# A decoder block with product-key experts: each pick fetched by two gathers of 4096-byte rows instead of one of 8192-byte rows

### What is the reference?

```python
def peer_ffn(h, w_pq, sub_keys, u_emb, v_emb):
    # 8 heads, 128*128 experts, 16 picks for each head and token; u_emb, v_emb: (16384, 1024)
    qry = (xb @ w_pq).reshape(t, PEER_HEADS, 2, PEER_HALF)
    sc = jnp.einsum('thpd,hpnd->thpn', qry, sub_keys)
    v1, i1 = lax.top_k(sc[:, :, 0], kk)
    v2, i2 = lax.top_k(sc[:, :, 1], kk)
    ...
    top_s, pos = lax.top_k(cand, kk)
    eid = jnp.take_along_axis(cid, pos, axis=-1)
    gate = jax.nn.softmax(top_s, axis=-1)
    u = u_emb[eid]
    act = jax.nn.gelu(jnp.einsum('thkd,td->thk', u, xb), approximate=False)
    vv = v_emb[eid]
    return jnp.einsum('thk,thkd->td', (gate * act).astype(xb.dtype), vv)

x = x + gt_f * peer_ffn(h, ...)      # gt_f: a slice of silu(c) @ w_ada + b_ada
return rmsnorm(x, norm_final_g)
```

### What does the change do?

The table of 16384 rows of 8192 bytes becomes two tables of 16384 rows of 4096 bytes. A pick is two gathers with the same ids, first the up rows into the first half of the slot, then the down rows into the second half, each with its own semaphore; VectorE waits for the first, TensorE for the second. Slots, their number and their release are unchanged. The six semaphores of the two row norms become three that count to 2, in the same places.

```diff
-def build(nc, own_in, ..., tables, experts, out):
+def build(nc, own_in, ..., tables, experts_up, experts_down, out):
...
-        gathered = [sem(f"gathered{s}") for s in range(RING)]
+        up_gathered = [sem(f"up_gathered{s}") for s in range(RING)]
+        down_gathered = [sem(f"down_gathered{s}") for s in range(RING)]
...
-        def gather_landed(e, j):
-            e.wait_ge(gathered[j % RING], 16 * (j // RING + 1))
+        def gather_landed(e, of, j):
+            e.wait_ge(of[j % RING], 16 * (j // RING + 1))
...
                 pool.wait_ge(*used(n - RING))
-                pool.indirect_dma_start(out=unit(n)[:], out_offset=None, in_=experts,
+                pool.indirect_dma_start(out=unit(n)[:, 0:D], out_offset=None, in_=experts_up,
                                         in_offset=bass.IndirectOffsetOnAxis(ap=eid[:, j:j + 1], axis=0)
-                                        ).then_inc(gathered[j % RING], 16)
+                                        ).then_inc(up_gathered[j % RING], 16)
+                pool.indirect_dma_start(out=unit(n)[:, D:UNIT], out_offset=None, in_=experts_down,
+                                        in_offset=bass.IndirectOffsetOnAxis(ap=eid[:, j:j + 1], axis=0)
+                                        ).then_inc(down_gathered[j % RING], 16)
...
             # VectorE
-                gather_landed(e, j)
+                gather_landed(e, up_gathered, j)
...
             # TensorE
-                gather_landed(e, j)
+                gather_landed(e, down_gathered, j)
...
-            sum_quarters(x2_squares, x2_sums)
+            sum_quarters(2)
...
-        "experts": np.concatenate([u_emb[0], v_emb[0]], axis=1),
+        "experts_up": u_emb[0],
+        "experts_down": v_emb[0],
```

More of the change, by code:

```diff
@@ L88, with build @@
 KIWI = ATT_D + ATT_H
-def build(nc, own_in, xT, stream, gate_whole, gate_halves, keys_in, rows_in, cols_in, kiwi_in, tables, experts, out):
+def build(nc, own_in, xT, stream, gate_whole, gate_halves, keys_in, rows_in, cols_in, kiwi_in, tables, experts_up, experts_down, out):
     with ExitStack() as ctx:
@@ L267, in build @@
         ret_ready, retT_ready, retT_copied = sem("ret_ready"), sem("retT_ready"), sem("retT_copied")
-        x1_squares, x1_sums, x1_root = sem("x1_squares"), sem("x1_sums"), sem("x1_root")
+        row_squares, row_sums, row_root = sem("row_squares"), sem("row_sums"), sem("row_root")
         hf_ready, hfT_ready, hfT_copied = sem("hf_ready"), sem("hfT_ready"), sem("hfT_copied")
@@ L277, in build @@
         dot_ready, gelu_ready, lhs_ready = sem("dot_ready"), sem("gelu_ready"), sem("lhs_ready")
-        x2_squares, x2_sums, x2_root = sem("x2_squares"), sem("x2_sums"), sem("x2_root")
         out_ready, stored = sem("out_ready"), sem("stored")
-        def gather_landed(e, j):
-            e.wait_ge(gathered[j % RING], 16 * (j // RING + 1))
+        def gather_landed(e, of, j):
+            e.wait_ge(of[j % RING], 16 * (j // RING + 1))
         block = ctx.enter_context(nc.Block())
@@ L408, in _ @@
             copy(mixT[:, 4:8, :], ps[:, RETT, 0:P].rearrange("p (r t) -> p r t", r=4), retT_copied)
-            e.wait_ge(x1_sums, 1)
-            e.activation(rs[:], ps[:, SUMS, 0:1], ACT.Sqrt, bias=eps[:]).then_inc(x1_root, 1)
+            e.wait_ge(row_sums, 1)
+            e.activation(rs[:], ps[:, SUMS, 0:1], ACT.Sqrt, bias=eps[:]).then_inc(row_root, 1)
             e.wait_ge(hfT_ready, 1)
@@ L433, in _ @@
             e.preload_act_table(ACT.Sqrt)
-            e.wait_ge(x2_sums, 1)
-            e.activation(rs[:], ps[:, SUMS, 0:1], ACT.Sqrt, bias=eps[:]).then_inc(x2_root, 1)
+            e.wait_ge(row_sums, 2)
+            e.activation(rs[:], ps[:, SUMS, 0:1], ACT.Sqrt, bias=eps[:]).then_inc(row_root, 1)
             e.wait_ge(out_ready, 2)
@@ L630, in _ @@
             e.wait_ge(*made(("out", 0)))
-            add_and_square(ps[:, MIXED, 0:DQ], mod[:, GT_M, :], x_own[:], x1[:], x1_squares)
-            e.wait_ge(x1_root, 1)
+            add_and_square(ps[:, MIXED, 0:DQ], mod[:, GT_M, :], x_own[:], x1[:], row_squares)
+            e.wait_ge(row_root, 1)
             link(e.reciprocal(rs[:], rs[:]))
@@ L725, in _ @@
             e.wait_ge(gate_ready, 1)
-            add_and_square(ps[:, MOD[GT_F], 0:DQ], expert_sum, x1[:], hf[:], x2_squares)
-            e.wait_ge(x2_root, 1)
+            add_and_square(ps[:, MOD[GT_F], 0:DQ], expert_sum, x1[:], hf[:], row_squares)
+            e.wait_ge(row_root, 2)
             link(e.reciprocal(rs[:], rs[:]))
@@ L992, in _, with sum_quarters @@
                     last.then_inc(units_used, 1)
[L994 to L998, removed]
+            def sum_quarters(count):
+                e.wait_ge(row_squares, count)
+                e.matmul(ps[:, SUMS, 0:1], same_token[:], ss[:], start=True, stop=True).then_inc(row_sums, 1)
+            sum_quarters(1)
             e.wait_ge(hf_ready, 1)
@@ L1133 @@
     nc = bacc.Bacc("TRN2", target_bir_lowering=False, num_devices=1)
-    names = ("own_in", "xT", "stream", "gate_whole", "gate_halves", "keys_in", "rows_in", "cols_in", "kiwi_in", "tables", "experts")
+    names = ("own_in", "xT", "stream", "gate_whole", "gate_halves", "keys_in", "rows_in", "cols_in", "kiwi_in", "tables", "experts_up",
+             "experts_down")
     args = [nc.dram_tensor(n, maps[0][n].shape, F32, kind="ExternalInput").ap() for n in names]
```

### What does the profiler show before the change?

How to read it: one execution, slowest core, us unless ns; L and a number is a source line. 1 busy time by engine, 2 the same in 40 slices (tenths; PEclk the granted TensorE clock), 3 DMA queues, 4 the chain that set the end, 5 groups by cost and what they waited for, 6 DMA issues and landing times.

```text
span 282.6 us, 3592 instructions; the slowest of 8 cores (280.5 to 282.6 us)
## 1 busy us (share of the span) xinstructions
PE 170.9 (60%) x1423; PEld 80.7 (29%) x1423; DVE 136.6 (48%) x354; ACT 38.1 (13%) x93; POOL 40.2 (14%) x47
## 2 busy tenths in 40 slices
PE   2893596997699999996367522417433343343353
PEld 2651164444343446554143101201000000000021
DVE  4023023059980698925020940899455445445532
ACT  2430040000100401024012001221000000000020
POOL 3000000000000000000000474207535234000000
PEclk9999577899689999999959655755555555555557
DMA  6999999999999999999999999999999999999960
GB/s 146 318 332 351 334 337 346 329 355 343 344 335 325 313 339 354 336 340 336 342 340 349 339 349 343 300 341 347 339 341 343 334 344 339 347 332 355 329 228 19
DMA packets 13424, 91.22 MB, mean 323 GB/s; under 512 B 1664, under 2 KB 2064, under 8 KB 2656
## 3 DMA queue, kind: packets, MB, share of 16 engines
q1 hardware_dynamic: 7632, 52.70, 54.7%
q0 software_dynamic: 5344, 36.00, 37.6%
q10 hardware_dynamic: 432, 2.29, 3.1%
HBM read 90.86 MB, written 0.13 MB: 322 GB/s over the span
## 4 chain that ended last, share of the span: by engine, by line
DMA 72%; PE 8%; another core or an unknown queue 7%; DVE 5%; issue 3%; POOL 2%; ACT 1%; SPq 1%; DVEq 0%
DMA ring<-stream 47%; DMA ring<-experts,eid 25%; POOL ring L319 2%; PE ps L1047 1%; PE ps L768 1%; PE ps L810 1%; PE ps L828 1%; DVE shared L715 1%; ACT shared L335 1%; PE ps L873 1%; PE ps L757 1%; SPq L297 1%; PE ps L1032 1%; PE ps L1019 0%
## 5 line engine op out<-in xcount | busy, mean ns | idle before, releaser
L1047 PE MATMUL ps<-ring,lhs 128*32 128x256 f32 x256 | 34.6, 631 | 59.9 <-DVE lhs L706 58.2
L319 POOL DMA_INDIRECT ring<-experts,eid x32 | 34.7, 1086 | 195.8 <-DVE eid L667 155.8
L820 PE MATMUL ps<-ring,h 128*128 128x512 f32 x128 | 60.1, 627 | 0.0
L715 DVE CUSTOM_DVE_ANT_0 shared<-ring,shared 128x1024 f32<-128x1024 f32 x32 | 39.2, 1226 | 39.4 <-DMA ring<-experts,eid 39.3
L820 PEld LDWEIGHTS ps<-ring,h 128*128 128x128 f32 x128 | 25.3, 202 | 31.0 <-issue 31.0
L1047 PEld LDWEIGHTS ps<-ring,lhs 128*32 128x32 f32 x256 | 7.6, 141 | 86.3 <-issue 86.3
L516 DVE CUSTOM_DVE_ANT_0 ring<-ring,c_row 128x1024 f32<-128x1024 f32 x24 | 27.7, 1222 | 0.0
L335 ACT ACTIVATE shared<-ps 128x512 f32<-128x512 f32 (+1 forms) x16 | 7.8, 516 | 72.0 <-PE ps L828 25.6
L432 ACT ACTIVATE gelus<-dots 128x1 f32<-128x1 f32 x32 | 6.5, 203 | 80.1 <-DVE dots L715 77.9
L757 PE MATMUL ps<-ring,c_col 128*32 128x256 f32 x128 | 10.9, 477 | 7.8 <-DMA ring<-stream 7.8
L1019 PE MATMUL ps<-ring,hfT 128*32 128x256 f32 x128 | 10.6, 471 | 5.2 <-DMA ring<-stream 5.2
(11 more groups left out here) (205 smaller groups left out, 167.1 us busy)
## 6 DMA issues: line engine op xcount, KB each, us to landing
ring<-stream SPq DMA_DIRECT2D x50, 1024.0 KB, 12.5
ring<-gate_whole POOLq DMA_DIRECT2D x3, 512.0 KB, 35.8
h<-xT ACTq DMA_DIRECT2D x1, 1152.0 KB, 8.6
h<-keys_in ACTq DMA_DIRECT2D x1, 1024.0 KB, 11.9
ring<-experts,eid POOLq DMA_INDIRECT x32, 34.3
ring<-gate_halves POOLq DMA_DIRECT2D x2, 256.0 KB, 35.9
kiwi<-kiwi_in POOLq DMA_DIRECT2D x1, 288.0 KB, 10.7
tab<-tables SPq DMA_DIRECT2D x1, 192.0 KB, 10.1
```

What stands on the lines that cost most here:

```text
L319: pool.indirect_dma_start(out=unit(n)[:], out_offset=None, in_=experts, in_offset=bass.IndirectOffsetOnAxis(ap=eid[:, j:j + 1], axis=0)).t ...
L715: e.tensor_tensor_reduce(u_prod, unit(n)[:, 0:D], h_spread, 1.0, 0.0, ALU.mult, ALU.add, dots[:, j:j + 1]).then_inc(dot_ready, 1)
L820: last = e.matmul(ps[:, banks[c], :], h[:, k, P * c:P * c + P], block_w, start=(k == 0), stop=(k == KC - 1))
L1047: last = e.matmul(ps[quarter(dq), EXPERTS, 0:DQ], lhs[j % LHS_RING][:], unit(n)[:, first:first + DQ], start=(j == 0), stop=(j == N_GATHERS ...
```

### How fast was the old version?

| | |
|---|---|
| time, median of 3 runs | 286.19 us (285.23 to 286.2) |
| the profiled execution | 284.69 us, span of its slowest core 282.6 us |
| span of all cores | 280.5 to 282.6 us |
| busy, share of the span | PE 60%, DVE 48%, ACT 13%, POOL 14% |
| read from HBM | 90.86 MB a core, mean 322 GB/s over the span |
| packets of the software queue (GpSimd) | 5344, 36.00 MB |
| chain of waits that ended last | DMA 72%, PE 8%, DVE 5%, POOL 2% |

### What happened to the run time?

New time over old: 1.0309, so slower.

| | before | after |
|---|---|---|
| time, median (4 runs each) | 285.88 us (285.23 to 286.2) | 294.3 us (293.46 to 296.46) |
| ratio, 95% interval | | 1.0309 (1.0281 to 1.0337) |
| spans of the cores, profiled execution | 280.5 to 282.6 us | 285.9 to 292.5 us |
| packets of GpSimd's queue, MB | 5344, 36.00 | 9952, 36.00 |

A forecast was written before the change was run, and what follows sets the result against it. The prediction took DMA transfers at 342 GB/s to bound the expert stage. A 1.2 us gain at the end, against a small loss at most from smaller packets, gave 285.1 us, range 283.2 to 288.4.

The forecast's parts named there:

- transfers bound the stage: Expert stage, 240 to 260 us: DMA engines busy at 0.99 moving 342 GB/s, while TensorE and VectorE idle half the time.
- The memory and not the packet sets 342 GB/s, a small loss at most: Gathers with half-size packets: with all eight cores reading, memory was expected to set the rate, with a small loss at most.
- The rival that the prediction priced: Gathers at 331 instead of 342 GB/s by fixed packet cost: 3.3 us more, 288.3 us in all; slower had chance 0.24.
- nothing else in the transfers changes: Gather transfers: the prediction said only that the bytes do not change and nothing is fetched earlier in steady state.
- The gain at the end: Last pick: up rows land 1.5 us ahead of down rows, so the last dot starts earlier; counted as 1.2 us gained.
- this limit: End of the kernel: the tail's blocks, landing in 273 to 274 us, might hold back the 1.5 us.
- Two issues of about 2.2 us for a pick stay under the transfer's 3.07 us: GpSimd in the expert stage: 32 added issues, two of 0.94 us and a gap per pick, stay off the path.

### Why was the prediction wrong: the bytes stayed, but their packets and their places did not?

The main cause: the kernel is bound by its transfers in the expert stage, and the change made the same 33.55 MB of gathers take longer, in two parts. With the two gathers of 4096-byte rows out of two tables the kernel took 2.5% longer than before on one chip (3.1% on another). With both halves as neighbours in one table, still by two gathers of 4096 bytes, it took 1.1% longer (0.7 to 1.5%): that is the price of small packets, with the doubled issues in it. With the two halves 64 MB apart in one table it took 2.85% longer (2.45 to 3.25%): the rest, 1.4 to 1.8%, is the price of the place. With 32 tiny extra gathers and the 8192-byte rows kept it took 0.3% longer (0.0 to 0.5%): the doubled issues are nearly free.

- That transfers bound the stage, with VectorE, TensorE and GpSimd off the path, was right. The DMA share was 1.00 from 240 to 260 us, against 0.99 before, while the rate fell from 342 to 319 GB/s on the slowest core. The chain that ended last does run through GpSimd's issues there (9% of the span, before 2%), but the DMA engines never lacked work in that stretch.
- "The memory and not the packet sets 342 GB/s, a small loss at most" failed. It took the rate as given by the total traffic of eight cores, on no row at all; the forecast of 285.1 us leaves about 0.1 us for it. For each 8192 bytes the packets took 381 ns on the average before, 393 ns as two of 4096 bytes with neighbours, and 397 to 400 ns in the changed kernel; over 256 such units on each DMA engine that is 3.1 us for the size alone and 4.1 to 4.9 us in all. The median packet shows a fixed part plainly: 159 ns against 309 ns, on every core, so 2 x 159 - 309 = 9 ns for each 8 KB; the rest lies in the slower packets. The rival that the prediction priced, 3.3 us by a fixed cost for each packet, had this term nearly right. The trace of before held 512 packets of 4096 bytes, those of the tail. Their mean, 181 to 201 ns by core where the load was already falling, shows no price beside 383 to 386 ns. Their median, 159 ns beside 309 ns, does, and the prediction didn't look at it.
- That nothing else in the transfers changes failed too, and nothing in the prediction asked about it. The 16 DMA engines came to the end less evenly: 5.0 to 5.9 us of idle time for the mean engine in the last 14 us, against 2.5 us before, 2.5 us with neighbours and 5.1 us with far rows. Tensor and vector work end behind the last data, so this is worth 2.5 to 3.4 us. The far halves also made the packets slower, by 4 to 5 ns for each 8 KB against neighbours on the same chip, which is 1.0 to 1.3 us. One gather of 8192 bytes had fetched both halves from one place; two tables, or one with the halves apart, do not.
- The gain at the end was sized at 1.2 us and didn't come. The up rows of the last pick did land ahead of its down rows, 1.3 us on the slowest core and 1.2 to 2.7 us by core, close to the 1.5 us forecast, and the last dot started with them. But TensorE can't finish before the tail's blocks, which land last. From their last data to its last product it took 1.2 to 1.3 us in the mean of the cores, before and after; from the last data to the end of the span it was 6.3 to 6.4 us, before and after. In the changed kernel's trace from the other chip the chain that ended last runs through one of these blocks and not through the last pick. The slowest core alone went from 6.8 us (275.8 to 282.6) to 6.3 us (286.2 to 292.5). The prediction named this limit and gave it too little weight.
- "Two issues of about 2.2 us for a pick stay under the transfer's 3.07 us" held: in a burst they took 2.4 to 2.75 us from pick to pick. What it missed is a side effect: on cores 0 to 3 the third part of the ids came 11 to 20 us later and the ring ran dry behind it. It looked like the cause in the trace. The kernel with extra gathers has the same late ids and a dry stretch, and lost 0.3%, though on its slowest core the mean DMA engine stood idle for 2.8 us more than before ahead of the last 14 us, against 1.6 us more on the slowest core of the changed kernel; the cores 4 to 7, with ids in time, grew longer as well, by 5.5 to 8.7 us.

The Trainium skill, DMA: Bandwidth & Descriptors, section "Why small descriptors are slow (HBM only)", says that each packet has a fixed overhead of a few cycles on the bus inside the DMA engine; the 9 ns in the median packets agree in kind. The Trainium skill, Perfetto Trace Analysis, section "DMA Optimizations", says that going from 2 KB to 4 KB or 8 KB can improve throughput much; here the step from 8 KB down to 4 KB made the same bytes take 3% longer with neighbours (393 against 381 ns) and 4 to 5% longer with the halves far apart (397 to 400 ns).

The Trainium skill, DMA: Bandwidth & Descriptors, section "Latency and other measured facts", says that DMA engines 7 and 15 are usually slower, by its best guess because the descriptors of GpSimd's transfers are read through the ports that they share. The trace doesn't number the engines, so it can't say which of them came last. But neighbours and far rows write the same number of descriptors, and only the far rows end unevenly, so the number of descriptors alone doesn't make it.

Open: why far halves make the engines uneven. That it hangs on the place in memory is shown (one table, same packets, same issues, 1.1% against 2.85%); the mechanism isn't.

### What carries over to other kernels?

Where the transfers are the bound, as here, halving the rows of a gather needn't be free even at the same number of bytes: take the packet's own time from the trace, at both sizes if both are there, and multiply by the count. Here it paid to keep together in memory what is fetched by the same index. Compare when the last data land and how the DMA share falls to the end, not only the rate in the middle. And a new wait or a dry stretch in the trace is a suspect, not a cause, until a kernel that has it alone shows its price.

### What did the runs show of the hardware that was not expected?

- While GpSimd issues gathers one behind the other, other engines of cores 0 to 3 come to a halt or crawl. On the slowest core of the changed kernel TensorE, in four blocks that it otherwise does in 2.9 us, started single matmuls 2.9 us apart, and went on at full pace only after GpSimd had stopped: the last issue of the burst began at 189.56 us, the pace rose at 193 us and was full at 196.67 us.

```profile
187.19 0.59 PE L771 MATMUL ps<-ring,c_col 128*32 128x256 f32 x1 [2.49 <-issue]
...
189.56 0.94 POOL L322 DMA_INDIRECT ring<-experts_down,eid  x1 [0.27 <-issue]
190.11 0.58 PE L771 MATMUL ps<-ring,c_col 128*32 128x256 f32 x1 [2.33 <-issue]
...
196.67 1.48 PE L771 MATMUL ps<-ring,c_col 128*32 128x256 f32 x9 [0.15 <-issue]
196.75 0.38 ACT L338 ACTIVATE shared<-ps 128x256 f32<-128x256 f32 x1 [17.86 <-remote]
```

  In the kernel before, with 14 issues ahead of the third part of the ids, the ids came at 186 to 188 us there; with 28 (24 of them in one burst) they came at 198 to 206 us in the changed kernel and at 202 to 204 us where 14 of the 28 were tiny extra gathers. On cores 4 to 7 they came at 177 to 179 us in all three. Why cores 0 to 3 alone do it is open.
- A gather of 64 partitions with 8192-byte rows moved its packets in 467 to 586 ns, one of 128 partitions in 384 ns: two gathers of 64 partitions for one of 128 made the kernel 16% slower. This was measured, not explained.
